# Scatter products of the experts in four column groups, and the loop item's rows fetched one item ahead

### What does this kernel compute?

```python
def moe(h, w_router, wg, wu, wd):
    logits = (h @ w_router).astype(jnp.float32)
    top_v, top_i = lax.top_k(logits, TOP_K)          # TOP_K = 2 of 8 experts
    wts = jax.nn.softmax(top_v, axis=-1)
    gate = jnp.sum(jax.nn.one_hot(top_i, N_EXPERTS) * wts[..., None], axis=-2)
    acc = jnp.zeros(h.shape, jnp.float32)
    for e in range(N_EXPERTS):
        acc = acc + gate[..., e, None] * swiglu(h, wg[e], wu[e], wd[e])   # 1024 -> 3584 -> 1024
    return acc
```

### Which lines change?

A scatter becomes four products of 32 stationary columns, one on each column group, that write the four 32-partition quarters of the same PSUM bank. Item 6 computes the row numbers of item 7, has them fetched by the indirect DMA and transposes them in its down stage, as the items before it do. The gather at the start of a loop round is gone. In its place each round gathers the next round's rows itself, after the fourth up chunk, as 12 products with the selection matrix stationary (32 columns) and 512 token columns moving, which ScalarE copies to `xg`; four 128x128 transposes follow after the fourth down tile. That work is done in the last round too. The gain row of the last norm (`g_final`) gets a place of its own, since `xg` is in use longer.

```diff
             gp.wait_ge(stored, 16 * 10)
-            for i in range(LOOP0 - 1):
+            for i in range(LOOP0):
                 fetch_rows(i, ITEM_TILES[i + 1])
-            gp.wait_ge(xe_ps, LOOP0)
-            gp.dma_start(xg[0:TT, :], bc(norm_final, 0, TT)).then_inc(xg_in, 16)
+            gp.wait_ge(xg_in, 16 * LOOP0)
+            gp.dma_start(g_final[0:TT, :], bc(norm_final, 0, TT)).then_inc(xg_in, 16)
...
+            def rows_of_next(i):
+                pe.wait_ge(P_ready, i + 2)
+                for j in range(NTC):
+                    for t in range(LT):
+                        for hf in range(2):
+                            q = 2 * hf + t
+                            last = mm(banks[CT * q:CT * (q + 1), 4, :], Pm[0:TT, j, CT * t:CT * (t + 1)],
+                                      xn[0:TT, j, 512 * hf:512 * (hf + 1)], start=(j == 0), stop=(j == NTC - 1),
+                                      skip_group_check=True)
+                last.then_inc(xe_ps, 1)
+
+            def turn_next(i):
+                pe.wait_ge(rows_sb, i * 1 + 1)
+                for b in range(4):
+                    last = tr(banks[:, 5, P * b:P * (b + 1)], xg[:, P * b:P * (b + 1)], ident)
+                last.then_inc(xe_ps, 1)
...
-                        if after:
+                        if isinstance(i, int):
                             pe.wait_ge(P_ready, i + 2)
...
+                    if c == 3 and not isinstance(i, int):
+                        rows_of_next(i)
...
-                    if k == 3 and after:
+                    if k == 3 and isinstance(i, int):
                         turn_rows(i, after)
+                    if k == 3 and not isinstance(i, int):
+                        turn_next(i)
                     if not isinstance(i, int) and k < 6:
+                        if k == 5:
+                            pe.wait_ge(xe_sb, i * 2 + 4)
                         rows_of_x(k)
...
-                mm(banks[:, 6 + c % 2, 0:T], ynat[0:CT * nt, c * P:(c + 1) * P], GT[0:CT * nt, :],
-                   start=True, stop=True).then_inc(so_ps, 1)
+                for q in range(4):
+                    at = c * P + CT * q
+                    last = mm(banks[CT * q:CT * (q + 1), 6 + c % 2, 0:T], ynat[0:CT * nt, at:at + CT], GT[0:CT * nt, :],
+                              start=True, stop=True, skip_group_check=True)
+                last.then_inc(so_ps, 1)
...
             def item(i, first, nt, before, after):
-                if not isinstance(i, int):
-                    pe.wait_ge(mt_sb, tiles_before(i))
-                    pe.wait_ge(P_ready, i + 1)
-                    gather(nt)
                 gate_stage(i, first, nt, before)
...
             def item(i, nt, after):
-                if not isinstance(i, int):
-                    act.wait_ge(xe_ps, i + 1)
-                    xe_copies(nt)
...
+                else:
+                    act.wait_ge(xe_ps, i * 2 + (LOOP0 + 2 - 2 * LOOP0))
+                    nc.scalar.copy(xg[:, 0:512], banks[:, 4, :]).then_inc(rows_sb, 1)
...
+                else:
+                    act.wait_ge(xe_ps, i * 2 + (LOOP0 + 3 - 2 * LOOP0))
+                    turned = banks[:, 5, :].rearrange("p (c h s) -> p c h s", c=4, h=2)
+                    for hf in range(2):
+                        nc.scalar.copy(xe[:, 4 * hf:4 * hf + 4, 0:CT * LT], turned[:, :, hf]).then_inc(xe_sb, 1)
```

More of the change, by code:

```diff
@@ L315, in build @@
         y_rms, y_ss, y_rstd = (arena[:, D + 4 * n:D + 4 * n + NTC] for n in range(3))
+        g_final = arena[:, NC * T - D:NC * T]
         rows_of = sb("rows_of", [P, 1], U32)
@@ L358, in build @@
             "P_ready", "G_ready", "xe_ps", "xe_sb", "tile_used", "mgu_ps", "msilu", "mhid", "mt_ps", "mt_sb"))
-        gt_ps, gt_sb, yn_sb, so_ps, so_added, yt_ps, y_scale, y_ready, y_stored = (sem(n) for n in (
-            "gt_ps", "gt_sb", "yn_sb", "so_ps", "so_added", "yt_ps", "y_scale", "y_ready",
+        gt_ps, gt_sb, yn_sb, so_ps, so_added, yt_ps, y_ready, y_stored = (sem(n) for n in (
+            "gt_ps", "gt_sb", "yn_sb", "so_ps", "so_added", "yt_ps", "y_ready",
             "y_stored"))
@@ L1285, in _ @@
             for i in range(LOOP0):
-                item(i, i == 0, ITEM_TILES[i], ITEM_TILES[i - 1], ITEM_TILES[i + 1] if i + 1 < LOOP0 else 0)
+                item(i, i == 0, ITEM_TILES[i], ITEM_TILES[i - 1], ITEM_TILES[i + 1])
             pe.wait_ge(table_ready, 1)
@@ L1289, in _ @@
             with pe.Fori(LOOP0, count) as i:
-                item(i, False, LT, NT, 0)
+                item(i, False, LT, NT, LT)
             pe.wait_ge(gt_sb, count)
@@ L1478, in _ @@
             for i in range(LOOP0):
-                item(i, ITEM_TILES[i], ITEM_TILES[i + 1] if i + 1 < LOOP0 else 0)
+                item(i, ITEM_TILES[i], ITEM_TILES[i + 1])
             act.wait_ge(table_ready, 1)
@@ L1482, in _ @@
             with act.Fori(LOOP0, count) as i:
-                item(i, LT, 0)
+                item(i, LT, LT)
             fn(y_rms[0:TT, 0:1], eps[0:TT, 0:1], ACT.Sqrt)
@@ L2017, in _ @@
                 item(i, False, LT, LT)
-            dve.wait_ge(xg_in, 16 * LOOP0)
+            dve.wait_ge(xg_in, 16 * (LOOP0 + 1))
             for j in range(NTC):
                 dve.wait_ge(rms_ready, 4 + j)
-                V.reciprocal(y_rstd[R, j:j + 1], y_rms[R, j:j + 1]).then_inc(y_scale, 1)
-                dve.wait_ge(y_scale, j + 1)
+                step(V.reciprocal(y_rstd[R, j:j + 1], y_rms[R, j:j + 1]))
+                step.settle()
                 stt(yout[R, j].rearrange("p (h d) -> p h d", h=2), banks[R, Y_PAIRS[j]:Y_PAIRS[j] + 2, :],
-                    y_rstd[R, j:j + 1], xg[R, :].rearrange("p (h d) -> p h d", h=2), ALU.mult, ALU.mult).then_inc(y_ready, 1)
+                    y_rstd[R, j:j + 1], g_final[R, :].rearrange("p (h d) -> p h d", h=2), ALU.mult, ALU.mult).then_inc(y_ready, 1)
 INPUTS = ["x_prompt", "x_sample", "state_pool", "cache_kv", "state_win", "page_table", "norm_mix", "w_pool",
```

### Where does the old version spend its time?

One profiled execution on the slowest core, in us unless ns is written; L12 is line 12 of the kernel. 1 busy time (PEld: TensorE's weight loads), 2 busy tenths in 40 slices (PEclk: granted clock), 3 DMA queues, 4 the chain that ended last, 5 costly groups with the idle time before them and its releaser, 6 DMA issues.

```text
span 1494.8 us, 31573 instructions
## 1 busy us (share of the span) xinstructions
PE 1464.5 (98%) x13941; PEld 845.4 (57%) x13941; DVE 314.7 (21%) x783; ACT 184.7 (12%) x462; POOL 35.3 (2%) x54
## 2 busy tenths in 40 slices
PE   9999999999999999999999999999999999999997
PEld 7887878778875567435435345335344345336344
DVE  5123222233256972200010110000010010110111
ACT  3000000001034652000010000000100000000001
POOL 3000000001000001000000000000000000000000
PEclk9999999999999999999999999999999999999998
DMA  9967566436426655899999999999999999999992
GB/s 324 353 274 277 217 253 241 159 133 195 142 90 202 179 147 215 341 367 399 412 410 425 425 408 424 405 351 378 425 407 424 427 407 408 424 366 383 383 425 92
DMA packets 95104, 475.31 MB, mean 318 GB/s; under 512 B 9992, under 2 KB 35768, under 8 KB 70127
## 3 DMA queue, kind: packets, MB, share of 16 engines
q1 hardware_dynamic: 92919, 467.58, 80.0%
q0 software_dynamic: 2048, 5.72, 1.2%
HBM read 469.39 MB, written 12.71 MB: 323 GB/s over the span
## 4 chain that ended last, share of the span: by engine, by line
PE 92%; DMA 4%; DVE 2%; ACT 1%; issue 1%; SPq 1%; DVEq 0%; ACTq 0%
PE banks L1165 35%; PE banks L1230 14%; PE banks L775 13%; PE banks L793 7%; PE banks L842 5%; DMA ring<-in_w_moe_gate 3%; PE banks L1266 2%; PE banks L1113 2%; PE banks L920 2%; PE banks L756 1%; PE banks L1175 1%; PE banks L1040 1%; PE banks L937 1%; DMA ring<-in_state_win 1%; PE banks L1140 1%; PE banks L1015 1%
## 5 line engine op out<-in xcount | busy, mean ns | idle before, releaser
L1165 PE MATMUL banks<-ring,arena 128*32 128x512 f32 (+1 forms) x5376 | 522.3, 541 | 4.7 <-DMA ring<-in_w_moe_gate 3.8
L1165 PEld LDWEIGHTS banks<-ring,arena 128*32 128x32 f32 x5376 | 168.0, 110 | 329.2 <-issue 326.3
L1230 PE MATMUL banks<-ring,arena 128*32 128x256 f32 x4704 | 258.8, 379 | 5.9 <-ACT arena L1464 2.5
L1230 PEld LDWEIGHTS banks<-ring,arena 128*32 128x32 f32 x4704 | 154.2, 110 | 103.5 <-issue 5.0
L775 PE MATMUL banks<-hT,ring 128*128 128x264 f32 x896 | 202.7, 387 | 0.0
L775 PEld LDWEIGHTS banks<-hT,ring 128*128 128x128 f32 x896 | 169.2, 190 | 37.1 <-issue 8.4
L1990 DVE TENSOR_TENSOR xT<-banks,xT 128x264 f32<-128x264 f32 x56 | 24.2, 432 | 500.0 <-PE banks L1266 500.0
L793 PE MATMUL banks<-arena,ring 128*128 128x264 f32 x448 | 101.4, 387 | 0.0
L793 PEld LDWEIGHTS banks<-arena,ring 128*128 128x128 f32 x448 | 84.6, 190 | 19.2 <-issue 5.0
L842 PE MATMUL banks<-hT,ring 128*128 128x264 f32 x256 | 57.5, 386 | 0.0
L2009 DVE TENSOR_TENSOR arena<-arena,banks 128x512 f32<-128x512 f32 (+1 forms) x42 | 24.2, 617 | 146.7 <-PE banks L1165 146.7
(11 more groups left out here) (318 smaller groups left out, 882.6 us busy)
## 6 DMA issues: line engine op xcount, KB each, us to landing
ring<-in_w_moe_gate SPq DMA_DIRECT2D x64, 1792.0 KB, 16.0
ring<-in_w_moe_up SPq DMA_DIRECT2D x64, 1792.0 KB, 14.6
ring<-in_w_moe_down SPq DMA_DIRECT2D x32, 2048.0 KB, 15.9
ring<-in_w_moe_down SPq DMA_DIRECT2D x32, 1536.0 KB, 17.6
arena<-in_cache_kv SPq DMA_DIRECT2D x64, 256.0 KB, 8.1
ring<-in_cache_kv SPq DMA_DIRECT2D x128, 128.0 KB, 2.2
ring<-in_w_ffn_gate SPq DMA_DIRECT2D x7, 2048.0 KB, 13.0
ring<-in_w_ffn_up SPq DMA_DIRECT2D x7, 2048.0 KB, 13.7
```

The costliest lines, as they stand in the source:

```text
L1165: last = mm(banks[CT * q:CT * (q + 1), 2 * t + part, 0:PART_W[part]], xe[:, c, CT * t:CT * (t + 1)], w[:, at:at + PART_W[part]], start=(c ...
L1230: last = mm(banks[CT * q:CT * (q + 1), 6 + place // 2, 256 * (place % 2):256 * (place % 2 + 1)], mh[:, t, at:at + CT], w[:, r, 256 * h:256 ...
```

### What were the times without the change?

| | |
|---|---|
| median of 3 runs | 1502.21 us (1498.89 to 1502.24) |
| profiled execution, its own time | 1496.74 us |
| its span in the trace | 1494.8 us |
| granted TensorE clock, mean | 0.992 of full speed |
| TensorE busy | 1464.5 us (98%) |
| expert gate and up products (L1165), busy | 522.3 us |
| expert down products (L1230), busy | 258.8 us |
| scatter products (L1266), busy | 39.9 us in 112 records |
| DMA busy share, 700 to 1300 us | 0.97 to 1.01 in each 100 us |

### Did it help?

The edit saved 0.93% of the run time.

| | before | after |
|---|---|---|
| median | 1500.8 us (4 runs, 1498.89 to 1502.24) | 1486.74 us (4 runs, 1485.39 to 1488.01) |
| profiled execution, its own time | 1496.74 us | 1487.97 us |
| its span in the trace | 1494.8 us | 1485.9 us |
| TensorE waiting for expert weights, from 640 us | 6.1 us | 10.8 us |

The ratio of after to before is 0.9907, with a 95% interval of 0.9888 to 0.9926: the kernel became 14 us faster. The forecast was 1490 us, 1483 to 1499. The profiled execution of before was quicker than its timed ones, so the two traces show 8.9 us of the 14; where the timed ones lost the rest, no trace shows.

What follows compares the result with a forecast made beforehand. The prediction took TensorE to set the pace in the expert stage. It summed -15 us for scatters, -1 for the loop and +3 for weight waits to about -12 us, or 1490 us, range 1483 to 1499.

Steps and rivals of the forecast that it cites:

- The sum of the forecast: Whole kernel: scatter -15 us, loop -1 and weight waits +3, given as about -12 us, or 1490 us.
- The scatter, 0.27 us saved at each of 56: Expert stage: a scatter falls from about 0.74 to 0.47 us, 15 us in all, or 10 if 0.1 us each stays.
- The loop, 1 us net: Item 6, its border and the loop round: gather and slow products go, added work comes, about 1 us net gained.
- the slow first chunk: First products after the old gather: 4.53 us where 3.04 is usual, so another 1.5 us gained.
- the additions: Item 6: 2.3 us of transposes at most, 0.5 us of small products; loop round: 2.6 us gather, 1.2 us transposes.
- Weights, 3 us given back: Two-tile items: a faster TensorE empties the ring sooner, so waits for weights grow by some 3 us.
- The forecast's premise: Expert stage: TensorE sets the pace, waiting only 3.8 us from 700 us on, so time saved there mostly shortens the end.
- The other side, pieces that do not overlap: Scatters: four pieces in sequence take near 1.8 us each, adding about 60 us, to 1562 us; chance of slower 0.08.

### Why was the prediction right in its sum, and where its steps missed?

The kernel became 14.1 us faster, 1500.8 to 1486.74 us, by one main cause: a scatter as one product of 128 columns among products on single column groups costs more, in itself and in the chunk behind it, than the same work as four products of 32 columns. That the four column groups stop before and after it is the reading of this: the records of the one product overlap with their neighbours by 0.07 us on either side, those of the split one by 0.18 to 0.19. Where the scatter has 96 rows, a gate chunk with its scatter fell from 3.79 to 3.46 us (two tiles) and from 5.29 to 4.96 us (three tiles). The scatters shortened TensorE's stream by 14.2 us and the loop part by 3 to 4 us, and waits for weights gave part of that back: in the two traces, from item 1 on, 9.9 us are left of it. Where the timed runs gain more than that stays open. With weight loads halved in the two items that wait, the change was worth 17.5 us. The scatters alone gained 6.4 us and the loop part alone 4.4 us; their sum, 10.8, is below 14.1, but each of the three is uncertain by 2 to 3 us. The sum of the forecast, 12 us, is in part luck: the loop was put too low and the loss to weights too low as well, and the two errors cancel in part.

**The scatter, 0.27 us saved at each of 56.** The forecast took 0.47 us for the split scatter from the rate of the down products, and 0.1 us more from the chunk next to it. Both were close: 0.45 us, and 3.01 where it was 3.14. The total was close as well, 14.2 against 15 us. The step that failed is that it took one price for all 56. The 40 scatters of 96 rows saved 0.33 us each and the 16 of 64 rows only 0.06. With those 16 run over 96 rows and zeros for the rest, their period fell from 5.22 to 4.96 us and the two items that hold them from 120.16 to 118.01 us. It is thus the 64 rows between products of 128 that cost, not their place, and the longer loading of 128 columns does not explain it, since these pieces have 32: their records overlap with the neighbours by 0.07 to 0.08 us, as those of the 128-column product do. This agrees with the Trainium skill, "TensorEngine Tiling (Array Packing)", Key Properties: a change of tiling mode drains the engine, where a change of tile within a mode does not. Of the two sizes, the trace shows the 64-row pieces with a cost of 0.26 us a scatter and the 96-row pieces without it.

**The loop, 1 us net.** It was worth more: the loop part alone gained 4.4 us (3 to 6), and its trace shows 3.6 us. The gather with its copies (6.3 us) and the slow first chunk (4.53 us, now 3.02) went as forecast. The mis-sized terms are the additions. The forecast counted two records for each transpose, as for a product, where the trace has one. So item 6 got 8 records and not 16, and as they are smaller than the 128x128 ones that gave the price, they took 0.64 us where 2.3 at most was set. The loop got 4 and not 8: 0.59 us, 0.42 net, where 1.2 was set. The loop's gather, 2.58 us, was as forecast (2.6), though the 109 ns a record behind it stood in no row; the trace has 107.5. The slow first chunk was the clock and not only the wait of 0.8 us ahead of it: half speed came with the gather in each of three profiles that have it there, and in none of the four without. When it begins and how long it lasts differ: the first chunk took 4.53 us in the kernel before, 5.27 us with the scatters alone changed and 6.16 us in the kernel before with halved loads, and 3.03 us with the loop part alone changed. So the loop part can be worth some 2 us more in one execution than in another.

**Weights, 3 us given back.** The mechanism was right and its place too, the two-tile items, but the size was put too low. By the lengths of the items it is 7.2 us: items 1 and 4 lost 7.4 and 7.1 us to the weights after, and 3.9 and 3.4 us before. TensorE's waits for weights alone grew by 4.7 us, from 6.1 to 10.8. The times give 3.4 us (17.5 less 14.1), each of the two uncertain by some 3 us, and can't decide it. A small part is half clock behind a wait of 2.5 us in item 1, where a down tile took 4.49 us that takes 2.73 at full clock; item 4 lost nearly as much at full clock. The forecast's premise, that time off TensorE's stream mostly comes off the end, thus failed in these two items. Those two items ran at 1.01 DMA share and 418 to 419 GB/s both before and after, so a faster TensorE could not shorten them. Their 16 scatters, 5.3 us on TensorE's stream, brought nothing to the end. The Trainium skill, "DMA: Bandwidth & Descriptors", Bandwidth, has 425 GB/s for a load of 16 MB with a single core at work. The trace agrees, with 426 GB/s in a stretch of item 1.

**The other side, pieces that do not overlap.** Had the four pieces of a scatter run one after another, the forecast saw 60 us lost. Their eight records of 264 columns took 0.45 us together where one product of 128 columns took 0.64, so they do overlap.

### What carries over to other kernels?

Between products that use the column groups one by one, a lone product over the whole array can cost more than the same work on single column groups, here 0.33 us at each of 40 scatters: try giving it the shape of its neighbours, in columns and in rows too, even if that means contracting over zeros. Price each form of a repeated operation by its own row: "56 scatters" were two groups with five times different savings. Before counting a saving on the busiest engine, go through the stages and strike out those in which a full DMA queue already ends last.

### What did the runs show of the hardware that was not expected?

- Four products of 32 columns over 64 rows, between products of 128 rows, took 0.58 us and left 4.65 us for the chunk behind them; over 96 rows they took 0.45 and 4.51 us.
- A run of 24 small products without a gap, and a wait of 0.8 us behind it, went with a fall of TensorE to half clock, and in one of three profiles the fall came ahead of the wait. In the kernel before the granted clock was 0.52 in the 1.7 us after the gather. With the scatters alone changed it fell within the gather, to 0.74 in its last 3 us, and was 0.67 over 10 us.
- A wait of 2.45 us for a weight tile, after smaller ones, was followed by a granted clock of 0.60 over 4 us in item 1 after the change. In item 4 of the same trace a wait of 2.44 us was not: the clock stayed at 1.00. With the loop part alone changed, a wait of 2.62 us in item 1 was, with 0.77 over the 5 us from 822 us on.
